# Later constants and a later attention schedule in a hybrid decoder layer on eight cores

### What does this kernel compute?

```python
h = rmsnorm(x, g_mix_norm)
z = h @ w_in                                   # q | k | v | B gate | C gate | h
q, k, v, b_gate, c_gate, hc = jnp.split(z, SPLITS, axis=-1)
q = rope(rmsnorm(q.reshape(bn, s_len, N_Q_HEADS, HEAD_DIM), g_q), pos)
k = rope(rmsnorm(k.reshape(bn, s_len, N_KV_HEADS, HEAD_DIM), g_k), pos)
u = c_gate * hc
o_attn = banded_window_attention(q, k, v, sinks)      # sample rows: cached_window_attention
conv = conv_w[0] * u_full[:, 0:s_len]
for j in range(1, CONV_K):
    conv = conv + conv_w[j] * u_full[:, j:j + s_len]
o_conv = b_gate * conv
mixed = jnp.concatenate([rmsnorm(o_attn, g_attn_out), rmsnorm(o_conv, g_conv_out)], axis=-1)
x = x + mixed @ w_o
x = x + jnp.square(jax.nn.relu(rmsnorm(x, g_mlp_norm) @ w_up)) @ w_down
gate = jax.nn.sigmoid(rmsnorm(x, g_ple_norm) @ w_ple_gate)
x = x + gate * (p @ w_ple)
```

### What was edited?

The constants are sent behind pair 3 (before: behind pair 1), the attention constants behind pair 4 (before: behind pair 2). The steps `sums_k`, `vt` and `scores` of TensorE, and the steps `norm_k`, `vt`, `rope_k`, `rope_q`, `mask0` to `mask3`, `probs0`, `probs1` and `probs2` of the other engines, are tied to a later unit. What each step computes is as it was.

```diff
-PE_AT = {"norm0": ("v", 0, 2), "sums_k": ("q", 1), "vt": ("q", 2), "sums_q": ("h", 0), "scores": ("c", 1),
+PE_AT = {"norm0": ("v", 0, 2), "sums_k": ("q", 3), "vt": ("c", 0), "sums_q": ("h", 0), "scores": ("h", 1),
          "pt": ("b", 3), "pv": ("oc", 0), "norma": ("oc", 5), "normc": ("p", 7),
          "norm1": ("up", 2), "norm2": ("gt", 1, 0)}

-SIDE_AT = {"norm0": ("k", 0), "norm_k": ("q", 2), "vt": ("q", 3), "gain_q": ("c", 0), "rope_k": ("q", 3), "norm_q": ("b", 0),
-           "rope_q": ("h", 0), "mask_s": ("c", 3), "mask0": ("h", 1), "mask1": ("b", 1), "mask2": ("c", 2), "probs0": ("c", 2),
-           "mask3": ("h", 2), "probs1": ("h", 2), "probs2": ("b", 2), "probs3": ("h", 3), "probs_s": ("b", 3),
+SIDE_AT = {"norm0": ("k", 0), "norm_k": ("c", 0), "rope_k": ("c", 0), "gain_q": ("c", 0), "vt": ("h", 0), "norm_q": ("b", 0),
+           "rope_q": ("b", 0), "mask0": ("b", 1), "mask1": ("c", 2), "mask2": ("h", 2), "probs0": ("h", 2), "mask3": ("b", 2),
+           "probs1": ("b", 2), "mask_s": ("c", 3), "probs2": ("c", 3), "probs3": ("h", 3), "probs_s": ("b", 3),
            "pt": ("p", 4), "pv": ("oc", 1), "mix_a": ("oc", 3), "norma": ("oa", 0), "normc": ("oc", 0),
            "norm1": ("dn", 0), "norm2": ("gt", 0)}

-            small = {1: [(const_in[:, :], "const", const_landed)],
-                     2: [(attn_in[:, :], "attn", attn_landed), (smp_in[:, :], "smp", attn_landed)],
+            small = {3: [(const_in[:, :], "const", const_landed)],
+                     4: [(attn_in[:, :], "attn", attn_landed), (smp_in[:, :], "smp", attn_landed)],
                      6: [(w_p[:, 1024:2048], "w_p_rest", wp_landed[2])]}
```

### Where does the old version spend its time?

The page is one execution under the profiler, slowest core; times in us unless marked ns, Lnnn a source line. Parts: engine busy times, 40 slices in busy tenths (PEclk is TensorE's granted clock), DMA queues, the critical chain, the costliest instruction groups (busy, mean ns, idle before and its releaser), DMA issues.

```text
span 209.9 us, 4097 instructions; the slowest of 8 cores (208.3 to 209.9 us)
## 1 busy us (share of the span) xinstructions
PE 201.4 (96%) x1711; PEld 196.0 (93%) x1711; DVE 78.2 (37%) x248; ACT 36.5 (17%) x92; POOL 26.2 (12%) x68
## 2 busy tenths in 40 slices
PE   8789979999989999999999999999999999999993
PEld 8768969899959999999999999999999999999993
DVE  0365736698736762333333333401110111011553
ACT  2321010649581230000000000000000000000421
POOL 0000131122403571000000000000110110111000
PEclk9999999999999999999999999999999999999999
DMA  6799999999999999999999999999999950000011
GB/s 143 227 322 312 341 315 333 329 343 334 336 334 337 332 337 306 350 336 334 345 320 347 331 343 326 332 325 336 326 339 322 301 200 5 0 0 3 13 52 40
DMA packets 10626, 55.67 MB, mean 265 GB/s; under 512 B 1216, under 2 KB 2640, under 8 KB 4464
## 3 DMA queue, kind: packets, MB, share of 16 engines
q1 hardware_dynamic: 10464, 55.26, 80.2%
q10 hardware_dynamic: 144, 0.16, 0.2%
HBM read 54.46 MB, written 1.08 MB: 265 GB/s over the span
## 4 chain that ended last, share of the span: by engine, by line
PE 77%; DMA 9%; DVE 6%; SPq 4%; issue 2%; ACT 1%; POOL 1%; POOLq 0%
PE banks L498 73%; DMA weights<-in_w 9%; SPq L314 1%; DVE stat L768 1%; SPq L317 1%; PE banks L399 1%; PE banks L427 1%; SPq L336 1%; DVE s_m L765 1%; SPq L334 1%; ACT s_s L542 1%; ACT p_t L562 0%; PE banks L379 0%; DVE conv L855 0%; PE banks L358 0%
## 5 line engine op out<-in xcount | busy, mean ns | idle before, releaser
L498 PE MATMUL banks<-x1g,weights 128*128 128x132 f32 x512 | 57.9, 276 | 0.0
L498 PE MATMUL banks<-sq,weights 128*128 128x132 f32 x512 | 57.8, 276 | 0.0
L498 PEld LDWEIGHTS banks<-x1g,weights 128*128 128x128 f32 x512 | 57.8, 190 | 0.0
L498 PEld LDWEIGHTS banks<-sq,weights 128*128 128x128 f32 x512 | 57.7, 190 | 0.0
L498 PE MATMUL banks<-h,weights 128*128 128x134 f32 (+2 forms) x288 | 38.1, 291 | 3.4 <-DMA weights<-in_w_kv 1.9
L498 PEld LDWEIGHTS banks<-h,weights 128*128 128x128 f32 x288 | 35.3, 190 | 5.8 <-issue 3.7
L871 DVE TENSOR_SCALAR relu<-banks 128x132 f32<-128x132 f32 x32 | 9.4, 295 | 37.9 <-PE banks L498 37.9
L603 ACT ACTIVATE x2g<-x,vec_p 128x132 f32<-128x132 f32 x8 | 3.2, 405 | 112.2 <-DVE x L877 112.2
L875 DVE TENSOR_TENSOR t_scaled<-banks,rvar 128x132 f32<-128x132 f32 x8 | 2.4, 295 | 51.4 <-PE banks L498 51.4
L498 PE MATMUL banks<-x2g,weights 128*128 128x132 f32 x128 | 14.7, 276 | 0.0
L498 PEld LDWEIGHTS banks<-x2g,weights 128*128 128x128 f32 x128 | 14.6, 190 | 0.0
(11 more groups left out here) (154 smaller groups left out, 135.9 us busy)
## 6 DMA issues: line engine op xcount, KB each, us to landing
weights<-in_w SPq DMA_DIRECT2D x48, 1024.0 KB, 18.0
x<-in_x_t SPq DMA_DIRECT2D x4, 260.0 KB, 8.1
weights<-in_w_kv SPq DMA_DIRECT2D x4, 256.0 KB, 8.7
out_y_t<-x SPq DMA_DIRECT2D x8, 66.0 KB, 1.6
w_p<-in_w_p SPq DMA_DIRECT2D x2, 256.0 KB, 4.1
w_p<-in_w_p_rest SPq DMA_DIRECT2D x1, 512.0 KB, 27.4
const_in<-in_const SPq DMA_DIRECT2D x1, 388.0 KB, 12.3
out_u_t<-u SPq DMA_DIRECT2D x1, 272.0 KB, 6.8
```

The source lines that it names most:

```text
L498: e = pe.matmul(bank, w[:, t * P:(t + 1) * P], operand(kind, k), start=(i == 0 and first), stop=(last and part is None))
```

### What were the times without the change?

| what | value |
|---|---|
| time, median of 3 runs | 211.85 us (211.67 to 212.98) |
| profiled execution: its own time | 212.01 us |
| its span on the slowest core | 209.9 us (208.3 to 209.9 over the cores) |
| TensorE (PE) busy | 201.4 us, 96% |
| VectorE, ScalarE, GpSimd busy | 78.2, 36.5, 26.2 us |
| granted clock of TensorE | 0.998 to 1.000 of full speed |
| chain that ended last | PE 77%, DMA 9%, DVE 6% |
| const_in | one transfer of 388 KB |
| attn_in, smp_in | one transfer each, of 264 and 8.4 KB |

### Did it help?

Slower: a run takes 0.65% more time than it did.

The kernel after takes 213.78 us (median), the one before in the same series 212.17 us: a ratio of 1.0065, 95% interval 1.0044 to 1.0087, or 1.4 us more. Of the eleven runs of each, one took over 236 us (in after with two cores at a mean clock of 0.871); such runs are in these two medians, but in no ratio and in no other median or count of this text.

The account below looks back on a forecast made before the run. TensorE was taken to set the time (PE busy 96% of the span), so only its idle stretches before 60 us count: 211.85 + 0 (constants) + 1.3 (later masks) = 213.15 us, predicted as 213.1, range 211.6 to 214.3.

Parts of the forecast that it names:

- 213.1 us, slower by 0.6%: Whole kernel: 211.85 + 0 + 1.3 = 213.15 us, given as 213.1, range 211.6 to 214.3; slower by over 1% had 0.17.
- The constants give 0 us, give or take 0.4: Before the first c unit: weights landing about 2.0 us earlier are used up by the wait for const and the head sums.
- Const lands near 27.15, and the c unit starts near 27.7: First c unit, before at 27.97: const, queued behind the weight pair, is relieved of 0.8 us; head sums then take 0.5 us.
- VectorE is one mask behind and 1.3 to 1.4 us late at the last tap: VectorE from the third mask to the last tap: one mask, 1.9 us, behind, less 0.5 us; 1.3 us enters the sum.
- The gaps behind 53 us: Small VectorE idle gaps before the last tap at 55.85, which may give back some of the 1.4 us lateness.
- The transposes come 2 us late, and the p_t copies with the last tap: Transposes at 53.80 follow ScalarE's probabilities, 2 us late; p_t copies, awaited at 58.66, follow the last conv, 1.3 us late.
- the chain that the prediction named: Last conv, then the p_t copies TensorE awaits at 58.66: late by 1.3 us, with nothing later absorbing it.
- the front: The stretch up to the first c unit, where the late constants were to give 0 us, give or take 0.4.
- the mask term: VectorE's later masks delay the last tap and p_t copies: plus 1.3 us in the sum.

### Why was the prediction right, and which sizes were off?

The main cause: VectorE takes its masks one unit later and idles 1.2 us ahead of the second b unit, so that the last convolution tap (the last step of the fourth b unit), and with it ScalarE's copies of the transposed probabilities (p_t), come 1.07 us later against TensorE. TensorE keeps to its fixed order and waits: from its first transpose of the probabilities to its sum over the gated convolution half it needs 5.93 us instead of 4.86. This is the stretch meant below. With masks 1 to 3 and probs 0 to 2 alone put one unit earlier it was 5.15 us and the kernel took as long as before (ratio 1.0002, 0.9981 to 1.0023), though constants, head sums and scores were late.

- **213.1 us, slower by 0.6%.** Measured 213.78 us against 212.17, ratio 1.0065 (1.0044 to 1.0087). Sign and size hold; the terms behind the sum do less well.
- **The constants give 0 us, give or take 0.4.** The median of the eight cores reached the q sums behind the first h unit at 30.62 us before and at 30.45 after, 0.2 us earlier: within what was said. The time says a bit more. With all steps late and the constants early the ratio was 1.0092 (1.0068 to 1.0116), with both late 1.0065; with constants and k steps late but scores and masks early it was 0.9952 (0.9908 to 0.9996), by the medians 0.9972. That is a gain of 0.3 to 0.5%, 0.6 to 1.0 us, with intervals almost as wide. The traces point at the latest core, though each is a single execution: it reached the q sums at 31.70 and 32.03 us in the two kernels with early constants, and at 30.46 to 31.53 in the four with late ones.
- **Const lands near 27.15, and the c unit starts near 27.7.** This was worked out from the core with the latest weights. On the latest core of after TensorE was released by const at 27.00 and the c unit started at 27.55, both within 0.2 us. On the slowest core of after it was 25.79 and 26.34. The mechanism was right: the wait changed its name from weights to const (1.13 us there, up to 1.78 on another core). The Trainium skill says the same of the order (DMA: Bandwidth & Descriptors, "Queues, rings and completion order"): each DMA engine consumes a queue's descriptors in ring order. The trace agrees: sent behind two more pairs, const landed 17.5 us behind its issue at 8.2 us instead of 12.3 us behind that at 7.0, so 6.4 us later, and two pairs (2.1 MB) at 334 GB/s take 6.3 us.
- **VectorE is one mask behind and 1.3 to 1.4 us late at the last tap.** It is late by 1.07 us (3.12 against 2.05 behind the first transpose). The term was a quarter too large. One mask, 1.9 us, came out: the third mask is 1.88 us late and the fourth 1.80. What was given back is 0.9 us instead of about 0.5, and it came between the fourth mask and the third b unit's last tap, which is 0.9 us late: there a wait of 0.33 us for GpSimd's product u fell away, the h unit had been taken ahead of the mask (0.2 us), and the sums and reciprocals of one pair of heads went behind the tap (0.26 us). These make up 0.8 us of it. The gaps behind 53 us, from which the prediction hoped for some, gave nothing: the lateness grew from 0.9 us to 1.07.
- **The transposes come 2 us late, and the p_t copies with the last tap.** This step missed for the transposes: they started in time, as ScalarE's scaling of the first two pairs of heads, 1.8 us late, was still early enough, and only their second half waited, 1.12 us, for the third pair. That wait took the place of the 0.67 us for the p_t copies, because both chains now ended together: with probs2 moved ahead of the sample rows' exponentials the p_t wait came back (0.68 us), and the stretch was no shorter (6.09 us). In the profiles of all six kernels the gated sum followed the last tap by 2.80 to 2.81 us (in after on a core at full clock), which is the chain that the prediction named.
- **Not foreseen: the clock.** On two of the eight cores in the profile of after the granted clock fell right behind the transposes and their wait: in stretches of 2 us it was 0.59 and 0.56 on one, 0.66 and 0.50 on the other, at or near the lower of its two levels (1.2 and 2.4 GHz). The four p units lasted 3.73 and 3.52 us instead of 2.08, which cost those cores 1.45 and 1.20 us. It isn't the main cause: with probs2 moved alone, no core's clock fell in that stretch, no core of its six runs had a mean clock under 0.995, and its median was still 1.1 us above that of before (212.77 against 211.67). It adds to it: in eight of the ten runs of after the slowest core was one with a mean clock of 0.987 to 0.990. The slowest of the cores above 0.992 was on average 0.4 us shorter than the slowest of all, and this is an estimate of the clock's share of the 1.4 us.

The sum was right in part by luck, because the errors of its terms offset each other: the front gave 0.2 us or more instead of 0, the mask term was 0.2 to 0.3 us smaller than said, and the fallen clock, left out, adds some 0.4 us.

### What carries over to other kernels?

A side step on an engine that keeps a fixed order can cost what it displaces, even if its consumer is far away: here the second mask moved past a point where VectorE idles, the idle time went unused, and the end of the chain came 1.07 us later. Measure such a chain against the consumer's own start (here the first transpose), not against the clock on the page, since the cores reach the same unit up to 1.75 us apart in the profile of before, and up to 2.07 us in another. A named wait that disappears when another step is moved may only have been the later of two; change one and read the length of the whole stretch.

### What did the runs show of the hardware?

TensorE's clock can fall behind a short wait, and need not. The eight cores of after all had the same 1.12 us wait amid the transposes, yet on only two did the granted clock then fall, to 0.50 to 0.66 in stretches of 2 us, for about 3.5 us; on the other six it stayed at 1.00. The Trainium skill (TensorE: Matmul & The Clock Gate, "What's actually happening") says that a gate sets TensorE's clock to a half or the whole by how busy it has been of late. The trace agrees on the two levels: the p units took 3.73 us at 0.59 and 0.56, and 2.08 us at 1.00. What told the two cores from the six, no run here shows. With the constants as before but all steps late, one of eight cores did the same (3.57 us). In the profile of before, the same transposes ran without that wait and no core's clock fell there.

Over all runs, the cores with a mean clock of 0.992 or less were 17 of 80 in after, 4 of 24 with the constants as before, 4 of 72 in before, and 2 of 80 with scores and masks as before. With masks 1 to 3 and probs 0 to 2 one unit earlier they were none of 72. With probs2 alone moved they were none of 48, though its transposes wait 0.98 or 0.99 us on every core of its profile, so a wait of that length does not bring the fall by itself. Where in the kernel the clock fell is known only for the profiled executions.

The wait for the last store at the kernel's end was 1.2 to 1.8 us on all cores of before and on five of after, and 2.3 to 2.5 us on the three others of after, with the same bytes; no run here shows why.
